# Feed-forward output products of a two-layer flow block: 16 of 22 contraction tiles as seven block products

## The edit

Of the output product's 22 contraction tiles 6 stay plain (TAIL); the other 16 are done in 2 rounds of 8. In a round, two sets of 4 hidden tiles, two sets of 4 output tiles, and two halves of the tokens form the 2 x 2 by 2 x 2 block product, and seven block products of contraction 4 tiles are made for each of 4 output tile pairs: first four products ("ahead") for each of the 4 pairs, then three ("behind") for each. The blocks that are sums of hidden tiles (T1 to T4) are computed by VectorE in the pair steps, two steps at a time (`sum_first`, `sums_second`), and stored in DRAM by GpSimd's queue. The blocks are loaded again in the rounds; the low parts of three of the seven are made by GpSimd. Results are copied out of PSUM and stored in DRAM as partial outputs: four per output tile, of which two are over half the tokens only for tiles 4 to 7. At the end the plain tail product (contraction 6 tiles in one accumulation) is made for each of the 8 output tiles, and the four partials are loaded into one of two buffers and added to `x` by VectorE (`add_y`). Weights are laid out anew on the host. Some semaphores of the prologue become semaphores of a stage, and the rows of the modulation sums that are kept in SBUF for the second person are moved through DRAM.

```diff
+ROUNDS, KH = 2, KT // 2
+TAIL = HT - ROUNDS * KT
+FFN_ITEMS = ROUNDS * (KH + KH // 2)
+FFN_PAIRS = HT + FFN_ITEMS + KH
+PHASES = [Phase("ev_in", 9, 9), Phase("ev_out", 4, 4), Phase("ffn0", FFN_PAIRS, KH),
+          Phase("rg_in", RT, 3 * RT), Phase("rg_out", KT, KT // 2), Phase("ffn1", FFN_PAIRS, KH)]
...
+    y_tile = [k.at(f"y_tile{n}", at, [P, Y, T]) for n, at in enumerate((H0 + 2 * KH * T, R0))]
...
+    s4 = [k.at(f"s4_{n}", at, [P, half_w]) for n, at in enumerate((SS0, SS0 + half_w, f.rr_at, f.rr_at + half_w))]
+    keep, step_sum = (k.at(f"{name}{layer}", f.rr_at + half_w + n * H, [P, f.banks, f.cols]) for n, name in enumerate(("keep", "step_sum")))
...
+            def load_y(m):
+                o, sem = m % KH, y_in[m % 2]
+                r = ROUNDS - 1
+                for name in (("sg", "u") if m < KH else ("c21", "c22")):
+                    e.wait_ge(y_out[name], 16 * (KH * r + o + 1 if name == "c22" else behind_y(r, o) + 1))
+                if m >= 2:
+                    e.wait_ge(y_added, Y * (m - 1))
+                t = y_tile[m % 2]
+                if m < KH:
+                    e.dma_start(t[:, :, 0:N], d["y"][:, :, m, 0:N].rearrange("r p n -> p r n")).then_inc(sem, 16)
                 else:
-                    e.wait_ge(plain_stored, 16 * PLAIN)
-                e.dma_start(hid_raw[g % 2][:, :, 0:N], d["hid"][HG * g:HG * g + HG, :, 0:N].rearrange("t p n -> p t n")
-                            ).then_inc(hid_in[g % 2], 16)
+                    e.dma_start(t[:, 0:ROUNDS, 0:N], d["y"][0:ROUNDS, :, m, 0:N].rearrange("r p n -> p r n")).then_inc(sem, 16)
+                    e.dma_start(t[:, ROUNDS:Y, 0:H], d["y"][ROUNDS:Y, :, m, 0:H].rearrange("r p n -> p r n")).then_inc(sem, 16)
...
+            load_block(0, B11)
+            load_block(0, T3)
+            load_ahead(0, 1, 1)
+            load_block(0, T2)
+            load_ahead(0, 1, 0)
+            load_block(0, T1)
+            load_block(0, B21)
+            load_block(0, T4)
+            store(LAST, 0)
+            load_block(0, B22)
+            store(LAST, 1)
+            for r in range(ROUNDS):
+                ends_here = r + 1 == ROUNDS
+                for o in (2, 3):
+                    load_ahead(r, o, 1)
+                    load_ahead(r, o, 0)
+                load_behind(r, 1)
+                load_behind(r, 0)
+                load_behind(r, 2)
+                if ends_here:
+                    for g in range(2):
+                        e.wait_ge(p_done, ahead(r, KH - 1) + g + 1)
+                        load_tail(g)
+                    e.wait_ge(p_done, ahead(r, KH))
+                    for part in range(3):
+                        load_x(part)
+                else:
+                    for j in (B11, T3, T2, T1):
+                        load_block(r + 1, j)
+                load_behind(r, 3)
+                load_ahead(r + 1, 0, 0)
+                load_ahead(r + 1, 0, 1)
+                if not ends_here:
+                    load_block(r + 1, B21)
+                    load_ahead(r + 1, 1, 1)
+                    load_block(r + 1, T4)
+                    load_ahead(r + 1, 1, 0)
+                    load_block(r + 1, B22)
+            e.wait_ge(p_done, behind(ROUNDS - 1, KH - 1) + 1)
+            load_tail(2)
+            for m in range(2):
+                e.wait_ge(p_done, behind(ROUNDS - 1, KH - 1) + m + 2)
+                load_y(m)
+            for i in range(KH):
+                if i + 1 < KH or not last:
+                    load_next(k, e, out_pair + i)
+                for m in range(2 * i + 2, min(2 * i + 4, KT)):
+                    load_y(m)
...
+            def store_sum(g, src, which):
+                e.dma_start(d["sums"][g, which, :, 0:H].rearrange("p (b n) -> p b n", b=f.banks), src[:, :, :]).then_inc(t_stored, 16)
+
+            def store_y(c, name, m, h, sem, count):
+                src = {"sg": f.sg, "c21": f.c21, "c22": f.c22, "u": f.u}[name]
+                e.wait_ge(sem, count)
+                e.dma_start(d["y"][c, :, m, h * H:(h + 1) * H].rearrange("p (b n) -> p b n", b=f.banks), src[:, :, :]
+                            ).then_inc(y_out[name], 16)
+
+            if spread_rows:
+                e.wait_ge(c_copied, 4)
+                e.dma_start(d["c_rows"].rearrange("p (n c) -> p n c", n=2), c_next[:, :, :]).then_inc(c_moved, 16)
+            for g in range(PARTNERS):
+                if spread_rows and g == LATE // PER_PAIR:
+                    e.wait_ge(late_used, used0 + 2 * LATE)
+                    for n in range(2):
+                        e.dma_start(c_row[n][:, :], d["c_rows"][:, n * half_w:(n + 1) * half_w]).then_inc(c_moved, 16)
+                e.wait_ge(t_made, 4 * g + 1)
+                store_sum(g, step_sum, S_T1)
+                e.wait_ge(t_made, 4 * g + 4)
+                store_sum(g, keep, S_T3)
+                store_sum(g, step_sum, S_T2)
+                store_sum(g, f.sg, S_T4)
+            for r in range(ROUNDS):
+                for o in range(KH):
+                    store_y(r, "sg", o, 0, head, ahead_heads(r, o) + 1)
+                    store_y(r, "c21", o + KH, 0, mix, ahead_mix(r, o) + O_C21)
+                    store_y(r, "c22", o + KH, 1, mix, ahead_mix(r, o) + O_C22)
+                    store_y(r, "u", o, 1, mix, ahead_mix(r, o) + O_C12)
+                    if o + 1 < KH:
+                        j = (B21, T4, B22)[o]
+                        e.wait_ge(block_hi, 7 * r + j + 1)
+                        e.tensor_tensor(f.q_lo[j][:, :, :], f.q_raw[j][:, :, :], f.q_hi[j][:, :, :].bitcast(F32), ALU.subtract
+                                        ).then_inc(later_lo, 1)
+                for o in range(KH):
+                    store_y(ROUNDS + r, "sg", o, 0, gate, behind_gate(r, o) + 1)
+                    store_y(ROUNDS + r, "c21", o + KH, 0, gate, behind_gate(r, o) + 2)
+                    store_y(ROUNDS + r, "u", o, 1, gate, behind_gate(r, o) + 3)
...
+            def out_product(r, o, j):
+
+                unit = j % 4
+                e.wait_ge(s_lo_done, slot_count(r, o, j))
+                if o == 0:
+                    e.wait_ge(*((block_lo, 4 * r + j + 1) if j < 4 else (later_lo, 3 * r + j - 3)))
+                for kk in range(KH):
+                    c1 = kk * P
+                    for p, (a, b) in enumerate(((f.s_hi[j], f.q_hi[j]), (f.s_lo[j], f.q_hi[j]), (f.s_hi[j], f.q_lo[j]))):
+                        for out, c in f.pieces(k, unit):
+                            mm = e.matmul(out, a[:, c1:c1 + P], b[:, kk, c:c + f.cols], start=(kk == 0 and p == 0),
+                                          stop=(kk == KH - 1 and p == 2))
+                mm.then_inc(p_done, 1)
+
+            def out_ahead(r, o):
+                for j in range(4):
+                    if o:
+                        waited = ((head, ahead_heads(r, o)), (mix, ahead_mix(r, o - 1) + O_C21), (mix, ahead_mix(r, o - 1) + O_C21),
+                                  (mix, ahead_mix(r, o)))[j]
+                    elif r:
+                        waited = ((gate, behind_gate(r - 1, KH - 1) + 1), (gate, behind_gate(r - 1, KH - 1) + 2), (gate, behind_gate(r, 0)),
+                                  (mix, ahead_mix(r, 0)))[j]
+                    else:
+                        waited = ((gate, 2 * LAST + 1), (mix, 7 * LAST + C21), (mix, 7 * LAST + C21), (mix, 7 * LAST + C12))[j]
+                    e.wait_ge(*waited)
+                    out_product(r, o, j)
...
+            for r in range(ROUNDS):
+                for o in range(KH):
+                    out_ahead(r, o)
+                for o in range(KH):
+                    out_behind(r, o)
+            rhs = lambda kk: (hid_hi[kk // HG][:, kk % HG, :], hid_lo[kk // HG][:, kk % HG, :])
+            for m in range(KT):
+                s = m % 2
+                e.wait_ge(k.split_lo[s], out_pair + m // 2 + 1)
+                e.wait_ge(k.acc_free[s], a0 + m // 2 + 1)
+                if m < 2:
+                    e.wait_ge(gate, behind_gate(ROUNDS, 0) - 1 + m)
+                product(k, e, s, k.acc[s], TAIL, rhs, N, ready=hid_lo_done if m == 0 else None).then_inc(k.acc_full[s], 1)
...
+            def sum_first(n):
+                e.wait_ge(mix, of(n, 7, HID2))
+                make_sum(step_sum, keep, f.c21)
+
+            def sums_second(n, g):
+                e.wait_ge(mix, of(n, 7, HID2))
+                make_sum(keep, f.c22, keep)
+                e.wait_ge(t_stored, of(g, 64, 16))
+                make_sum(step_sum, f.c22, step_sum)
+                e.wait_ge(t_made, of(g, 4, 3))
+                make_sum(f.sg, f.c21, step_sum)
...
+            def out_upper(r, o):
+                e.wait_ge(head, ahead_heads(r, o) + 1)
+                e.wait_ge(p_done, ahead(r, o) + 3)
+                if ahead_y(r, o):
+                    e.wait_ge(y_out["u"], 16 * ahead_y(r, o))
+                e.tensor_tensor(f.u[:, :, :], f.sg[:, :, :], f.bank(k, 2), ALU.add).then_inc(mix, 1)
```

(132 more changed lines are left out.)

339 lines of the change are left out of this document (246 added, 93 removed).

## The program it belongs to

```python
D_FF = -(-(8 * D_MODEL) // (3 * 256)) * 256   # 2816

def swiglu(h, w_in, w_out):
    gate, up = jnp.split(h @ w_in, 2, axis=-1)
    return (jax.nn.silu(gate) * up) @ w_out
...
        x_lat = x_lat + m_lat[5] * swiglu(modulate(rmsnorm(x_lat, norm2_g[i]), m_lat[3], m_lat[4]),
                                          ffn_w_in[i], ffn_w_out[i])
```

## Baseline

| what | value |
| --- | --- |
| median of 3 runs | 3159.47 us (3159.35 to 3160.96) |
| profiled execution, span | 3158.5 us |
| TensorE busy | 3017.3 us (96%) |
| VectorE busy | 2133.8 us (68%) |
| ScalarE busy | 1089.4 us (34%) |
| GpSimd busy | 374.2 us (12%) |
| moved by DMA | 305.77 MB, mean 97 GB/s |
| HBM read, written | 243.09 MB, 61.08 MB |
| matmuls of the output stage (L304, from the hidden tiles) | 1760 + 880 |
| matmuls of the pair steps (L2573) | 5040 |

### Its profile

The page is one execution under the profiler, slowest core; times in us unless marked ns, Lnnn a source line. Parts: engine busy times, 40 slices in busy tenths (PEclk is TensorE's granted clock), DMA queues, the critical chain, the costliest instruction groups (busy, mean ns, idle before and its releaser), DMA issues. The chain is left out here.

```text
span 3158.5 us, 41430 instructions
## 1 busy us (share of the span) xinstructions
PE 3017.3 (96%) x15610; PEld 2532.1 (80%) x15610; DVE 2133.8 (68%) x3129; ACT 1089.4 (34%) x1435; POOL 374.2 (12%) x280
## 2 busy tenths in 40 slices
PE   7999987999868999999999999899989999999999
PEld 5788875555657899999998888787867788888887
DVE  5767666666897196777756666678784676665666
ACT  4221254444212152222221111577862433333121
POOL 1100012776211200000000001100041000000000
PEclk7999997999989999999999999999999999999999
DMA  5455400002213214444534222211114222224232
GB/s 207 145 192 175 135 3 1 1 1 96 110 47 109 82 56 139 147 151 151 161 103 163 73 90 74 81 40 43 33 50 147 74 80 80 86 86 160 88 107 107
DMA packets 102716, 305.77 MB, mean 97 GB/s; under 512 B 11879, under 2 KB 21479, under 8 KB 100552
## 3 DMA queue, kind: packets, MB, share of 16 engines
q1 hardware_dynamic: 85800, 263.76, 24.9%
q10 hardware_dynamic: 12800, 23.07, 2.0%
q0 software_dynamic: 4000, 17.37, 1.6%
HBM read 243.09 MB, written 61.08 MB: 96 GB/s over the span
## 5 line engine op out<-in xcount | busy, mean ns | idle before, releaser
L304 PE MATMUL bank<-hid_pair,w_hi 128*128 128x512 f32 (+1 forms) x1760 | 423.1, 370 | 1.8 <-DVE x L2179 1.8
L2179 DVE SCALAR_TENSOR_TENSOR x<-bank,c_mods,x 128x1024 f32<-128x1024 f32 (+1 forms) x280 | 273.7, 1007 | 195.6 <-PE bank L304 195.6
L304 PEld LDWEIGHTS bank<-hid_pair,w_hi 128*128 128x128 f32 x1760 | 307.3, 188 | 61.0 <-DVE x L2179 2.1
L284 ACT ACTIVATE w_hi<-w_raw 128x1024 fp32r<-128x1024 f32 x111 | 117.3, 1057 | 602.7 <-PE bank L304 419.4
L2643 ACT ACTIVATE slot_hi<-w_raw 128x512 fp32r<-128x512 f32 x240 | 151.1, 631 | 385.5 <-PE bank L2573 213.1
L2573 PE MATMUL bank<-t_hi,slot_hi 128*128 128x320 f32 (+1 forms) x960 | 270.4, 336 | 0.0
L2573 PE MATMUL bank<-t_lo,slot_hi 128*128 128x320 f32 (+1 forms) x960 | 270.3, 336 | 0.0
L2573 PE MATMUL bank<-t_hi,slot_lo 128*128 128x320 f32 (+1 forms) x960 | 270.3, 336 | 0.0
L290 DVE TENSOR_TENSOR w_lo<-w_raw,w_hi 128x1024 fp32r<-128x1024 f32 x111 | 140.2, 1264 | 175.0 <-ACT w_hi L284 174.3
L304 PE MATMUL bank<-hid_pair,w_lo 128*128 128x512 f32 (+1 forms) x880 | 240.0, 370 | 0.0
L2818 DVE TENSOR_TENSOR slot_lo<-w_raw,slot_hi 128x512 fp32r<-128x512 f32 x240 | 164.9, 688 | 65.8 <-ACT slot_hi L2643 62.8
(11 more groups left out here) (498 smaller groups left out, 6037.4 us busy)
## 6 DMA issues: line engine op xcount, KB each, us to landing
w_raw<-in_weights SPq DMA_DIRECT2D x194, 512.0 KB, 3.7
ada_rows<-in_ada_rows SPq DMA_DIRECT2D x64, 256.0 KB, 2.7
c_rows<-in_ada_rows SPq DMA_DIRECT2D x64, 256.0 KB, 2.8
hid_raw<-hid_scratch SPq DMA_DIRECT2D x11, 1280.0 KB, 5.8
hid_scratch<-c SPq DMA_DIRECT2D x40, 320.0 KB, 3.3
ada_early<-in_ada_early SPq DMA_DIRECT2D x48, 256.0 KB, 3.1
hid_raw<-hid_scratch SPq DMA_DIRECT2D x11, 1024.0 KB, 5.0
hid_scratch<-c SPq DMA_DIRECT2D x40, 256.0 KB, 4.2
```

The lines of the kernel that those rows point to most:

```text
L284: e.activation(k.w_hi[s][:, :], k.w[s][:, :], ACT.Copy).then_inc(k.split_hi[s], 1)
L304: mm = e.matmul(out[:, c:c + m], w[:, c1:c1 + P], x[:, c:c + m], start=(first and kk == 0 and n == 0), stop=(last and kk == kt - 1 and n = ...
L2179: ins = e.scalar_tensor_tensor(out=k.x[:, m, a:b], in0=k.acc[s][:, a:b], scalar=gate(m, n), in1=old[:, m, a:b], op0=ALU.mult, op1=ALU.add)
```

## Expected

TensorE was taken to bound the kernel: 50 us of matmuls saved, less 11 and 11 for the tails and 8 for the seams, nets 20 us (0.6%). Likeliest 3139 us, range 3116 to 3168.

## Measured

The kernel needs nearly the same time, 0.32% more.

The kernel with the change takes 3170.41 us (median of 8 runs, 3165.13 to 3178.22); the kernel before, in the same runs, 3159.65 us. The ratio is 1.0032 with a 95% interval of 1.0023 to 1.0041: slower by 0.3%, a little but beyond doubt. The profiled execution spans 3169.3 us.

The account below looks back on a forecast made before the run.

Parts of the forecast that it names:

- A saving of 50 us: Output stages of both layers: matmuls removed save 28 us in layer 0 and 22 us in layer 1.
- What bounds, and what is saved: Pair and output stages, both layers: TensorE busy 100 of 100 us; narrower products cost nothing per column; 50 us less.
- the saving of 28 us: Layer 0 output stage: 1584 matmuls (309 us) become 1344 narrow ones (197 us) and a tail of 432 (84 us).
- The chain in the tail: Layer 0 tail: late adding of tiles 0 and 1 delays loads and weights; product 4 starts at 53 us, not 42.
- The tail's loss: Tails of both layers: waiting for partials to load and be added costs 11 us per layer in the sum.
- 7.0 us of adding per tile: Layer 0 tail: VectorE adds an output tile's four partials in 4 x (1.29 + 0.48) = 7 us.
- the two seams: Block loads and 56 partial stores per layer probably cost 5 to 10 us at the seams; 8 in the sum.
- The rival way to slower: Rounds' traffic near 250 GB/s holds ScalarE, weight splits come late; 32 tile steps lose 2 us each; slower 0.15.

Follow-up runs that it names:

- run 336: Not a follow-up run: "run" is a verb here; the rounds of layer 0 execute 336 matmuls in 49 us.

## Afterwards

### Why the prediction was wrong

**The main cause.** The change takes out matmuls worth 50 us, but it stores partial sums in DRAM, four for each of 8 output tiles, loads them again, and leaves all their adding to the end of each layer, which cannot hide it. With one partial added in place of four, hardly any partials stored or loaded, and two steps put in a better order, the kernel took 3121.5 us in place of 3170.4. The amount of VectorE's work in the output stage of layer 0 is nearly what it was (210.8 us for 203.0); what changed is its place, 88 us of it in the last 107. VectorE starts on tiles 0 and 1 only after the second tail product, and in layer 0 it then has as much work per tile as TensorE (10.45 us against 10.5). So what it is late by, TensorE pays. Adding the partials of tiles 0 and 1 ahead of reading their accumulators took the kernel to 3153.2 us, from 0.3% slower than before to 0.3% faster. That order also lets the later loads start 12 to 16 us sooner; what each of the two is worth was not measured. In layer 1 late loads take most of the rest.

**Where 60 us went.** A saving of 50 us became a loss of 11 in the profiled spans. Layer 0's output stage gave back 20 us, all in its tail (106.7 us for 84.2 us of products; about 3 us of that distance the kernel before had too, 312.0 us for 308.8 of products). Layer 1's gave back 37 us: 20 in the rounds of block products (172.1 for 151.7 us) and 17 in the tail (87.5 us, where the saved matmuls alone leave 71). Some 4 us are left outside these stages; the pair steps of layer 0, which make the sums of blocks, have one new wait of 2.0 us. The 3121.5 us with everything of the partials taken out are a ratio of 0.9877 to before, so 39 us of the 50 are there once the partial outputs cost next to nothing. Against the forecast, a gain of 20 us, 31 us are missing: 9 in the tail of layer 0, 6 in that of layer 1, 12 in the rounds of layer 1 and the 4 outside.

**What bounds, and what is saved: right.** The prediction held that TensorE is the bound and that narrow 320-column matmuls cost the same per column. The rounds of layer 0 run 336 of them in 49 us, 0.146 us each, and the saving of 28 us would be whole if it ended there. VectorE did have room for the block sums (78 of 100 us busy in the pair steps, TensorE still 100).

**The chain in the tail: right in kind, and in its first step in size.** The prediction said that product 4 starts 53 us into the tail of layer 0 in place of 42, because two tiles are added late and weights queue behind partials. It started at 1928.9 - 1873.1 = 55.8 us.

**The tail's loss: the term that was mis-sized.** It was put at 11 us a layer in the sum (some 10 in layer 1 by its own working); layer 0 lost 20 and layer 1 17. The step that failed is to take the loss to be over once product 4 runs. It assumed 7.0 us of adding per tile. Three of the four full tiles took 9.3 to 9.4 us: in each tile one 1024-wide add takes about 3.8 us (3.87 in tile 1, 3.78 in tile 2) and not 1.27, while GpSimd sums squares for 2.95 us; tile 0, added when GpSimd does nothing, takes 6.8. In layer 1, where GpSimd sums nothing, the adding took 5.24 us per tile, as put (5.1). With 2.9 us more for splitting and reading, that is 12 us per tile in the first half and 10.45 in the second, against 10.5 of products: VectorE is the bound, and nothing is made up. Without GpSimd's part the first half would be some 9.4 us per tile (an estimate: 12.0 less the 2.6 by which the long add is longer), under the 10.5 of products; no run took the sums of squares away, so that they tip the balance is argued and not shown. That VectorE sets the pace showed when the adding was done first: TensorE still waited 1.4, 1.3 and 1.25 us, 12 us apart. With the loads of tiles 2 to 7 gone and the adding kept, this tail was still 104.5 us; with one add of four and all loads kept it was 92.9, and 84.8 only when both were cut and the order changed. The page "SBUF — State Buffer" of the Trainium skill, section "SBUF: two separate sides", has that a VectorE operation with two SBUF inputs and a GpSimd operation that reads SBUF hold a shared port in turn, each for a whole instruction; the trace agrees: the long add began 0.16 us after GpSimd's instruction and ended 1.1 us after it, 2.6 us longer than the others.

**Layer 1's rounds: the other term that was mis-sized.** The sum held 8 us for the two seams and nothing for the rounds between them; the rounds of layer 1 alone lost 20, with 12 waits of TensorE spread over them. The prediction looked at the traffic of the rounds for layer 0 (24 MB in 98 us) and held it for a danger; layer 0 took it without a wait. The danger was real in layer 1, which it did not work out: there the products of a tile are a quarter shorter, but the weights are as large. In its last quarter of the rounds the queues moved 308 GB/s on average, a block of 1 MB took 9 to 13 us to land where 5.0 us had been read before, and the weights queued behind 4 MB of x: one load of 0.5 MB took 16.7 us, and TensorE waited 3.7 us for its parts. Storing the partials only in 64 columns and loading none beyond tiles 0 and 1 gave back 10 us in these rounds and 10 in the tail. Issuing x behind the weights took 9 us off the rounds (172.1 to 163.2), but the time alone does not show it clear of noise, neither by itself (3170.4 to 3169.4) nor on top of the earlier adding (3153.2 to 3147.7). The waits add to 11.9 of the 20 us; the other 8 are matmuls that took longer (160.2 us for 151.7). When the traffic of the partials is gone (162.0 us), 10 us stay: waits of 5.9 us for copies, weight parts and sums, and 4.4 us of longer matmuls. No run took these away.

**The clock.** Each long wait costs more than itself. After TensorE had waited 12.4 us in the tail of layer 1 of the changed kernel, the next four 512-column matmuls took 2.04 us, where four took 1.07 before it; from 3129 to 3135 us the granted clock is 0.51, the level of 1.2 GHz. In the 10 us before the wait it was 1.00, the level of 2.4 GHz. The same follows the wait of 3.7 us in the rounds: 0.50 for the next 3 us and 0.53 for the 3 after, and 16 matmuls in 6 us where 26 fit. The prediction priced waits at their length alone. In the page "TensorE: Matmul & The Clock Gate" of the Trainium skill, section "What's actually happening", the clock is told as having only these two levels, set by how busy TensorE has lately been; the rows agree.

**The rival way to slower.** Late landings in every tile step, 2 us each, 3205 us: its kind came true in layer 1 alone, at 20 us of rounds and not 64. The measured 3170.4 us lies 2 us beyond the top of the range; the direction was missed: slower had been given a chance of 0.15.

### What to carry to other kernels

A block scheme that saves matmuls turns one long accumulation into partial results that are stored, loaded and added apart: cost those per output tile, in the stage where they are made, against the matmuls that are left there, with the adder's busy time as it is beside what else runs there. When an engine has no slack in a stage, a late start is never made up, so give it its first work while it is idle; here that order decided between slower and faster. Price traffic in the stage with the shortest products, and issue what is needed last (x) behind what is needed next (weights).

### What the runs showed of the hardware that was not expected

- A 1024-wide VectorE add with two inputs in SBUF took 3.87 us where a GpSimd sum of squares of 2.95 us ran beside it, and 1.27 us otherwise: it began 0.16 us after the other engine's instruction and ended 1.1 us after it. In layer 1, with GpSimd summing nothing, all such adds kept 1.3 us.
- Layer 0's rounds ran 196 us without a single wait of TensorE at up to 324 GB/s of DMA traffic; layer 1's, with the same number of weight loads in 0.77 of the time, lost 20 us at 225 to 308 GB/s.
- In the peaks DMA moved over 400 GB/s. In the tail of layer 0 a load of 0.5 MB of weights took 9.2 us (median of 8) from issue to landing, against 3.9 over the whole kernel.
- A wait of TensorE as short as 2.5 us was followed by a lower granted clock: 0.53 for 3 us, from 1.3 us after its end on, in the rounds of layer 1 of the run with everything of the partials taken out. After waits of 1.4 us in the tail of layer 0, with the partials of tiles 0 and 1 added first, it stayed at 1.00.
